# A six-layer network on one core: order of the delta-rule projections, layer ends summed over four blocks, and norms whose tiles VectorE takes two behind

## The edit

Three parts. (1) Delta rule: in each head's turn the next head's keys and queries come ahead of the two gates, in weights, in TensorE's pieces, in VectorE's takes and in ScalarE's silus; the first head's first value half is made whole before the recurrence of head 0, and the counts of pieces and takes are set anew. (2) Layer ends: in the latent-attention layer the outputs of heads 6 and 7 of the pairs, in the even layer the last two blocks of the convolution branch and the last group of the state-space branch, are one sum of four blocks per output tile; the other outputs move forward. (3) Norms: VectorE works the tiles two behind instead of one, with a third buffer for the squares ahead of the even layer, and the norms of the second pool layer and of the odd layer are `summed` too. Two hunks of bookkeeping for the new slots are left out.

```diff
@@ -430,14 +430,20 @@
...
                 emitted["vector"] = m + 1
-                if m:
+                if not summed and m:
                     lo(dve, m - 1)
                 if summed and m >= 2:
-                    dve.wait_ge(*ae.of(f"square {m - 1}"))
-                    if m > 2:
-                        dve.wait_ge(*ve.of(f"summed {m - 2}"))
-                    dve.tensor_tensor(Rt[:, :], sq[:, 0, :] if m == 2 else Rt[:, :], sq[:, (m - 1) % 2, :], ALU.add)\
-                       .then_inc(*ve.done(f"summed {m - 1}"))
+                    lo(dve, m - 2)
+                    add_square(dve, m - 2)
+
+            def add_square(dve, k):
+
+                if k:
+                    dve.wait_ge(*ae.of(f"square {k}"))
+                    if k > 1:
+                        dve.wait_ge(*ve.of(f"summed {k - 1}"))
+                    dve.tensor_tensor(Rt[:, :], sq[:, 0, :] if k == 1 else Rt[:, :], sq[:, k % 2, :], ALU.add)\
+                       .then_inc(*ve.done(f"summed {k}"))
@@ -482,6 +488,9 @@
...
                     tile_vector(dve, m)
+                if summed:
+                    lo(dve, KD - 2)
+                    add_square(dve, KD - 2)
                 lo(dve, KD - 1)
@@ -518,7 +527,7 @@
...
-            nv = norm(n, param(f"norm_g{(0, 3)[l]}"))
+            nv = norm(n, param(f"norm_g{(0, 3)[l]}"), l == 1)
             G = D * 2 // 4 // P
@@ -753,6 +762,7 @@
...
             sums = gp[:, 0, :, :]
+            pair = [stg[:, 0, 0:2, :], stg[:, 1, 0:2, :], gp[:, 1, :, :]]
@@ -772,7 +782,7 @@
...
             def out3_at(m):
-                return (S, 0, OUT3 + m // 4, m % 4)
+                return (S, 0, OUT3 + m // 2, m % 2)
             OUTA, OUTB, OUT3 = 49, 57, 65
@@ -805,42 +815,42 @@
...
                 dve.wait_ge(*ae.of(f"squares {m}"))
-                a = stg[:, 0, 0:2, :] if m == 1 else sums
+                a = pair[0] if m == 1 else sums
                 if m > 1:
                     dve.wait_ge(*ve.of(f"summed {m - 1}"))
-                dve.tensor_tensor(sums, a, stg[:, m % 2, 0:2, :], ALU.add).then_inc(*ve.done(f"summed {m}"))
+                dve.tensor_tensor(sums, a, pair[m % 3], ALU.add).then_inc(*ve.done(f"summed {m}"))
...
                     dve.tensor_tensor(gains[:, :], g1, g2, ALU.mult).then_inc(*ve.done("gains"))
-                if 2 <= m < KD - 1:
-                    summed(dve, m - 1)
-                if 1 <= m < KD - 1:
-                    dve.wait_ge(*before[m - 1])
-                    raw_lo(dve, m - 1)
+                if m >= 2:
+                    if m > 2:
+                        summed(dve, m - 2)
+                    dve.wait_ge(*before[m - 2])
+                    raw_lo(dve, m - 2)
...
                 act.wait_ge(*before[m])
-                if m >= 2:
-                    act.wait_ge(*ve.of(f"summed {max(1, m - 2)}"))
+                if m >= 3:
+                    act.wait_ge(*ve.of(f"summed {max(1, m - 3)}"))
                 if m < KD - 1:
-                    act.activation(stg[:, m % 2, 0, :], xT[:, m, :], ACT.Square, scale=math.sqrt(EPS))\
+                    act.activation(pair[m % 3][:, 0, :], xT[:, m, :], ACT.Square, scale=math.sqrt(EPS))\
                        .then_inc(*ae.done(f"scaled {m}"))
-                act.activation(stg[:, m % 2, 1, :], xT[:, m, :], ACT.Square, scale=g1[:, m:m + 1])\
+                act.activation(pair[m % 3][:, 1, :], xT[:, m, :], ACT.Square, scale=g1[:, m:m + 1])\
                    .then_inc(*ae.done(f"squares {m}"))
...
             def sums_tensor(pe):
-                last = (KD - 1) % 2
+                last = pair[(KD - 1) % 3]
                 pe.wait_ge(*ve.of(f"summed {KD - 2}"))
...
                 pe.wait_ge(*ae.of(f"squares {KD - 1}"))
-                pe.matmul(wbank(1), ones, stg[:, last, 1, :], start=False, stop=True)
+                pe.matmul(wbank(1), ones, last[:, 1, :], start=False, stop=True)
                 pe.wait_ge(*ve.of("scaled last"))
-                pe.matmul(wbank(3), ones, stg[:, last, 0, :], start=False, stop=True).then_inc(*te.done("norms"))
+                pe.matmul(wbank(3), ones, last[:, 0, :], start=False, stop=True).then_inc(*te.done("norms"))
@@ -869,8 +879,8 @@
...
                 dve.wait_ge(*before[KD - 1])
-                dve.wait_ge(*ve.of(f"summed {KD - 3}"))
-                dve.scalar_tensor_tensor(out=stg[:, (KD - 1) % 2, 0, :], in0=xT[:, KD - 1, :], scalar=EPS,
+                dve.wait_ge(*ve.of(f"summed {KD - 4}"))
+                dve.scalar_tensor_tensor(out=pair[(KD - 1) % 3][:, 0, :], in0=xT[:, KD - 1, :], scalar=EPS,
                                          in1=xT[:, KD - 1, :], op0=ALU.mult, op1=ALU.mult).then_inc(*ve.done("scaled last"))
@@ -1322,10 +1332,14 @@
...
+            def yb_rows(k):
+
+                return (xh[:, k, :], xl[:, k, :]) if k < 6 else (yh[:, k - 4, :], yl[:, k - 4, :])
+
             def ln_hi(act, k):
                 act.wait_ge(*ve.of(f"y {k}"))
-                act.wait_ge(*done(in_at(3, 5)))
-                act.activation(xh[:, k, :], conv31[:, k, :], ACT.Copy).then_inc(*ae.done(f"yb hi {k}"))
+                act.wait_ge(*done(in_at(3, 5) if k < 6 else OUTA + 7))
+                act.activation(yb_rows(k)[0], conv31[:, k, :], ACT.Copy).then_inc(*ae.done(f"yb hi {k}"))
@@ -1343,7 +1357,7 @@
...
                 dve.wait_ge(*ae.of(f"yb hi {k}"))
-                dve.tensor_tensor(xl[:, k, :], conv31[:, k, :], xh[:, k, :].bitcast(F32), ALU.subtract)\
+                dve.tensor_tensor(yb_rows(k)[1], conv31[:, k, :], yb_rows(k)[0].bitcast(F32), ALU.subtract)\
                    .then_inc(*ve.done(f"yb lo {k}"))
@@ -1398,9 +1412,11 @@
...
                 for m in range(KD):
-                    product(pe, S, 0, OUTB + m, 0, xh, xl, [ve.of(f"yb lo {k}") for k in range(KD)])
+                    product(pe, S, 0, OUTB + m, 0, xh, xl, [ve.of(f"yb lo {k}") for k in range(6)])
+                end = [[yb_rows(k)[a] for k in (6, 7)] + y_rows(3)[a] for a in range(2)]
                 for m in range(KD):
-                    product(pe, *out3_at(m), *y_rows(3), [ve.of(f"3 y lo {k}") for k in range(2)])
+                    product(pe, *out3_at(m), *end, [ve.of(f"yb lo {k}") for k in (6, 7)] +
+                            [ve.of(f"3 y lo {k}") for k in range(2)])
                     behind("tensor", pe, n, m)
@@ -1459,17 +1475,19 @@
...
                     if p == 5:
-                        for k in (4, 5, 6, 7):
+                        for k in (4, 5):
                             ln_hi(act, k)
...
                 hi_after(act, S, 0, OUTA + 7, True)
+                for k in (6, 7):
+                    ln_hi(act, k)
                 for m in range(KD):
...
                     behind("scalar", act, n, m)
-                    if m % 4 == 3:
-                        hi_after(act, S, 0, OUT3 + m // 4, True)
+                    if m % 2:
+                        hi_after(act, S, 0, OUT3 + m // 2, True)
@@ -1519,10 +1537,12 @@
...
                     if p == 8:
-                        for k in (4, 5, 6, 7):
+                        for k in (4, 5):
                             ln_lo(dve, k)
...
                 add_tile(dve, S, 0, OUTA + 7, 0, 7)
+                for k in (6, 7):
+                    ln_lo(dve, k)
                 for m in range(KD):
@@ -1719,6 +1739,7 @@
...
                 silu(act, QQ, 0)
+                hi_after(act, S, 0, in_at(0, V0), True)
                 q_square(act, 0)
@@ -1774,12 +1795,12 @@
...
                 yield from take_and_taps(dve, V1, i)
+                if i < H - 1:
+                    yield from take_and_taps(dve, K, i + 1)
+                    yield from take_and_taps(dve, QQ, i + 1)
                 for d in range(2):
...
                     yield
-                if i < H - 1:
-                    yield from take_and_taps(dve, K, i + 1)
-                    yield from take_and_taps(dve, QQ, i + 1)
                 for h, x in halves[i]:
@@ -1924,10 +1945,10 @@
...
-                hi = [in_at(i, V0)] if i == 0 else []
-                hi += [in_at(i, V1), z_at(i, 0), z_at(i, 1)]
+                hi = [in_at(i, V1)]
                 if i < H - 1:
                     hi += [in_at(i + 1, K), in_at(i + 1, QQ)]
+                hi += [z_at(i, 0), z_at(i, 1)]
                 hi += [at["out", h, x] for h, x in halves[i]]
@@ -1965,24 +1986,25 @@
...
                         silu(act, V1, i)
-                hi_after(act, S, 0, hi[2], True)
-                z_silu(act, i, 0)
-                hi_after(act, S, 0, hi[3], True)
-                z_silu(act, i, 1)
-                hi_after(act, S, 0, hi[4], True)
-                hi_after(act, S, 0, hi[5], True)
+                for j in hi[2:5]:
+                    hi_after(act, S, 0, j, True)
+                if i < H - 1:
+                    silu(act, K, i + 1)
+                    silu(act, QQ, i + 1)
+                for d in range(2):
+                    z_silu(act, i, d)
+                if i:
```

(72 more changed lines are left out.)

## What the kernel has to compute

```python
for i in range(4):                       # pool, gdn, mla, pool
    h = rmsnorm(x, norm_g[i]); x = x + mixer(h)
x = rmsnorm(x, final_g)
x = even_layer(x, ...)                   # SSD and a 31-tap convolution with a layer norm
x = odd_layer(x, ...)                    # differential attention

def gdn_mixer(h, w_in, conv_w, a_log, dt_bias, norm_g, w_out):
    proj = h @ w_in
    qkv, gate, b_raw, a_raw = split(proj)
    q, k, v = split(silu(causal_depthwise_conv(qkv, conv_w)))     # 4 taps
    q = l2norm(q) * DK ** -0.5; k = l2norm(k)
    beta = sigmoid(b_raw); g = -exp(a_log) * softplus(a_raw + dt_bias)
    o = chunk_gated_delta_rule(q, k, v, g, beta)                   # 8 heads
    o = rmsnorm(o, norm_g) * silu(gate)
    return o.reshape(B, S, GDN_V) @ w_out
```

## The kernel as it stood

| | |
|---|---|
| median of 3 runs | 2616.25 us (2616.12 to 2619.71) |
| the profiled execution | 2617.41 us, span 2615.6 us, granted clock 0.992 |
| TensorE busy | 2549.6 us (97%) |
| VectorE busy | 1601.2 us (61%) |
| ScalarE busy | 1027.4 us (39%) |
| GpSimd busy | 1162.6 us (44%) |
| DMA | 198.62 MB, 76 GB/s |

### Profiler output for the unedited kernel

How to read it: one execution, slowest core, us unless ns; L and a number is a source line. 1 busy time by engine, 2 the same in 40 slices (tenths; PEclk the granted TensorE clock), 3 DMA queues, 4 the chain that set the end, 5 groups by cost and what they waited for, 6 DMA issues and landing times.

```text
span 2615.6 us, 31966 instructions
## 1 busy us (share of the span) xinstructions
PE 2549.6 (97%) x11990; PEld 2007.2 (77%) x11990; DVE 1601.2 (61%) x2696; ACT 1027.4 (39%) x1610; POOL 1162.6 (44%) x1447
## 2 busy tenths in 40 slices
PE   8999989999999999999999999999999999999998
PEld 6888877888888877777777788887887776767776
DVE  5644665666766644434343556555998986367776
ACT  3222353444433353333333332224544657444442
POOL 5665533333333355333343265665554434433331
PEclk9999999999999999999999999999999999999999
DMA  3233211111111132222222122222222111221110
GB/s 137 97 101 101 97 63 57 57 57 57 57 57 57 49 106 81 71 71 75 79 79 79 57 99 89 88 97 98 97 96 75 64 49 63 91 72 57 65 62 35
DMA packets 58856, 198.62 MB, mean 76 GB/s; under 512 B 6992, under 2 KB 9552, under 8 KB 58704
## 3 DMA queue, kind: packets, MB, share of 16 engines
q1 hardware_dynamic: 55824, 192.90, 21.8%
q10 hardware_dynamic: 2880, 3.67, 0.5%
HBM read 192.09 MB, written 2.10 MB: 74 GB/s over the span
## 4 chain that ended last, share of the span: by engine, by line
PE 81%; DVE 11%; ACT 4%; issue 2%; DMA 0%; SPq 0%; DVEq 0%; ACTq 0%
PE psum L318 21%; PE psum L320 20%; PE psum L319 20%; DVE psum L943 4%; PE psum L1810 3%; PE psum L2624 1%; PE psum L2609 1%; PE psum L2627 1%; PE psum L3071 1%; DVE xT L505 1%; PE psum L1816 1%; ACT whi L280 1%; PE psum L3048 1%; PE psum L2600 1%; PE psum L445 1%
## 5 line engine op out<-in xcount | busy, mean ns | idle before, releaser
L295 POOL TENSOR_TENSOR wlo<-raw,whi 128x256 fp32r<-128x256 f32 x1436 | 1162.1, 841 | 1419.4 <-ACT whi L280 1418.8
L318 PE MATMUL psum<-xh,whi 128*128 128x512 f32 x1816 | 757.9, 417 | 8.0 <-DVE xl L426 5.5
L320 PE MATMUL psum<-xh,wlo 128*128 128x512 f32 x1816 | 711.7, 392 | 0.0
L280 ACT ACTIVATE whi<-raw 128x1024 fp32r<-128x1024 f32 (+1 forms) x367 | 379.0, 1036 | 846.7 <-PE psum L320 822.8
L319 PE MATMUL psum<-xl,whi 128*128 128x512 f32 x1816 | 710.3, 391 | 0.0
L318 PEld LDWEIGHTS psum<-xh,whi 128*128 128x128 f32 x1816 | 342.9, 189 | 93.6 <-issue 22.1
L319 PEld LDWEIGHTS psum<-xl,whi 128*128 128x128 f32 x1816 | 343.2, 189 | 74.5 <-issue 12.2
L320 PEld LDWEIGHTS psum<-xh,wlo 128*128 128x128 f32 x1816 | 342.0, 188 | 74.8
L505 DVE TENSOR_TENSOR xT<-psum,xT 128x512 f32<-128x512 f32 x240 | 160.9, 685 | 159.8 <-PE psum L320 159.7
L599 DVE TENSOR_TENSOR pool_u<-psum,R 128x512 f32<-128x512 f32 x32 | 22.1, 692 | 131.7 <-PE psum L320 131.6
L318 PE MATMUL psum<-pool_yh,whi 128*128 128x512 f32 x256 | 101.2, 396 | 0.0
(11 more groups left out here) (553 smaller groups left out, 4442.3 us busy)
## 6 DMA issues: line engine op xcount, KB each, us to landing
raw<-weights_dram SPq DMA_DIRECT2D x335, 512.0 KB, 3.2
raw<-weights_dram SPq DMA_DIRECT2D x32, 384.0 KB, 2.8
xin<-x_dram SPq DMA_DIRECT2D x4, 512.0 KB, 7.9
mla_xrot<-sq ACTq DMA_DIRECT2D x32, 64.0 KB, 2.0
out_dram<-y SPq DMA_DIRECT2D x4, 512.0 KB, 2.6
g_masks<-gdn_masks_dram ACTq DMA_DIRECT2D x1, 384.0 KB, 3.8
par<-params_dram SPq DMA_DIRECT2D x1, 326.5 KB, 4.0
mwork<-positions_dram ACTq DMA_DIRECT2D x1, 256.0 KB, 3.0
```

The lines of the kernel that those rows point to most:

```text
L280: act.activation(whi[:, q, 0:nk * nm * P], raw[:, q, 0:nk * nm * P], ACT.Copy).then_inc(hi_ready[q], 1)
L295: last = pool.tensor_tensor(wlo[:, q, part], raw[:, q, part], whi[:, q, part].bitcast(F32), ALU.subtract)
L318: pe.matmul(gbank(b), whi[:, q, c:c + P], h, start=k == 0, stop=False)
L320: done = pe.matmul(gbank(b), wlo[:, q, c:c + P], h, start=False, stop=k == nk - 1)
```

## Forecast, written ahead of the run

TensorE, busy for 97% of the span, was taken to bound the kernel. Terms of 10.2 + 6 + 3 + 3 + 1 = 23.2 us less gave a forecast of 2593 us, between 2583 and 2604 us.

## On the chip

The kernel now needs 1.4% less time.

The changed kernel takes 2577.86 us (median of 4 runs, 2577.63 to 2581.35) against 2616.32 us for the kernel before (4 runs): 38.5 us less, a ratio of 0.9855 with a 95% interval of 0.9841 to 0.987.

The account below looks back on a forecast made before the run.

Parts of the forecast that it names:

- Work removed: Norms of two layers: eight products of squares each become two, 12 fewer at 0.85 us on TensorE, 10.2 us won.
- the terms for VectorE two tiles behind: Layer ends: 3 us of the 5.5 us low-part waits, and 1 us of the 5.0 us ahead of the even layer.
- a little more: Whole kernel: gain slightly above 23.2 us if the clock recovers; no size given.
- The delta rule: Keys and queries ahead of gates save 6 us of waits for N; value product in the 342-368 us gap saves 3.
- The rival: VectorE's sums hold TensorE 5 us at each of four layer ends, head 0 loses 5.5: 2629 us; slower, chance 0.03.
- The other half: Delta rule, slower case: thinned head 0 gives its 5.5 us back with the turns unchanged.

Follow-up runs that it names:

- the whole norm part alone: Kernel before plus VectorE two tiles behind and both further norms summed on VectorE, with two-block output tiles and the old delta-rule order: 2594.3 us, ratio 0.9906.

## Review

### Why the prediction was right in direction and too small in size

The main cause of the measured 38.5 us is that TensorE waits less for VectorE at the layer ends and in the delta rule, with less time at the lower clock that came with these waits, and makes 12 products fewer. It came in three nearly separate parts: VectorE working two tiles behind took 13.2 us off when put in alone, the delta rule's new order 12.7 us alone, and the two further norms summed on VectorE 11.8 us (undone alone in the changed kernel). The longer sums took off nothing alone (0.4 us, inside its interval). Together that is 38.1 us; each figure has an interval of 2.5 to 4 us to either side.

- **Work removed: right.** The forecast took 12 products of squares at 0.85 us of pitch from TensorE, 10.2 us. The after trace has them gone and one still costs 0.86 us; putting them back costs 11.8 us.
- **The steps that failed: the terms for VectorE two tiles behind.** The forecast counted 3 us of the 5.5 us that TensorE waited for the norms' low parts, and 1 us of the 5.0 us ahead of the even layer, the latter because VectorE's work per tile looked as heavy as TensorE's. Alone the second tile of distance took off 13.2 us, so the two terms were short by 9.2 us, which is 60% of the whole miss of 15.3 us. VectorE's work is as heavy as the forecast said (2.89 us a tile afterwards, against TensorE's 2.80), but it was not what set VectorE's pace. VectorE added a tile, then stood idle for 0.86 to 1.31 us until ScalarE had read that tile, and only then went on, so tiles came every 4.12 us ahead of the even layer and every 3.47 us at the end of the delta-rule layer. The idle time ended with ScalarE's high part of the tile (the first half of the operand split) at the delta rule's end, and with its square, the wait that the forecast named, ahead of the even layer. Two behind, VectorE's next work is ready, and the two waits shrink to 0.4 and 1.4 us, 8.7 us less.
- **The clock had no term in the sum.** The forecast named it only as "a little more". At the two layer ends with these waits TensorE's granted clock had stood at its lower level of 1.2 GHz for 3.3 and 3.4 us. With the waits gone these stretches show 1.00, in every kernel with VectorE two behind and in none with one. At half speed that is worth up to 3.3 us, and 8.7 + 3.3 = 12.0 us of the 13.2 are found. The Trainium skill, in TensorE: Matmul & The Clock Gate, section "What's actually happening", says that a monitor passes fewer clock pulses according to how busy the array has been recently; the traces agree, the low level came with waits of 5.0 and, in two pieces, 4.1 us and went when they did. Over the whole span the mean granted clock rose from 0.992 to 0.995, an estimated 16 us less at the lower level and up to 8 us of time; it fits TensorE's busy time, which fell by 20.3 us where the removed products make up 10.2.
- **The delta rule: mechanism right, size short by 3.7 us.** The forecast had 6 us from the next keys and queries ahead of the gates and 3 us from the first value product in the gap at the layer's start. N is the matrix that VectorE makes from a head's keys and on which the head's first dependent products wait; the wait for it at head 1 fell from 6.2 to 1.7 us. But the clock had dropped there too, and the turn after it took 66.67 us with a clock of 0.97 against 64.67 at 1.00, another 2.0 us that had no term in the sum; and the turns of heads 5 and 6 became 1.3 us shorter each, without the 1.5 us of issue gaps that TensorE showed in them. The gap at the layer's start was filled in part and in part moved: TensorE's idle time from R (the norm's last step) to head 0's N fell by 2.3 us (6.4 to 4.1 with the new order alone), not by the whole gap, for it now waits 4.0 us for head 0's N instead of 2.0. The chain through VectorE and ScalarE up to N did not get shorter (25.8 us before, 27.0).
- **The rival did not come, but half of it was real.** The forecast named VectorE, loaded with more sums, as the way to slower. With the two norms summed and VectorE still one tile behind the kernel took 2626.98 us, 10.2 us more than before: TensorE waited 15.2 us for low parts, 4.8 us at each of the two new ends, close to the 5 us that the forecast gave an end. (Its sum for four ends counts anew the 4.1 and 5.0 us that two of them cost already.) The other half did not come: head 0, with 24 products fewer between its steps, gave nothing back: with the new order alone TensorE's idle time between head 0's N and head 1's fell from 6.2 to 1.8 us. The added distance is what turned this into a gain: the same two norms two behind took 9.3 us off (2603.6 to 2594.3 us) even at output tiles of two blocks.
- **The longer sums.** Alone they did nothing that can be told. Beside the norms they may be worth some: the whole norm part alone took 2594.3 us; less the 12.7 us of the order that would be 2581.6 us, and the changed kernel with the longer sums stands at 2577.86. No run took only the longer sums out of the changed kernel, and 3.7 us is no more than the interval of the figures that it is worked out from. The traces of these two kernels show where they differ outside the delta-rule layer: 1.3 us less from the latent attention's R to the second pool layer's (564.0 to 562.7) and 3.0 us less from the even layer's R to the odd layer's (448.6 to 445.6), that is, in the two stretches whose ends have the longer sums; the last stretch is 1.3 us longer (331.3 to 332.6), and the one ahead of the even layer is equal. TensorE's waits for low parts go from 2.0 to 0.4 us.

### What to carry to other kernels

When an engine in a chain of tiles looks fully loaded, take its pitch from start to start and subtract its instructions: here 1.31 of 4.12 us was a round trip to another engine and back for the tile just made, which one more tile of distance, with a third buffer for the squares, removed without removing any work (whether the buffer was needed was not tried). Do that before giving the engine more to do: the same two added sums cost 10.2 us at one tile of distance and gave 9.3 us at two. And count a wait of TensorE of some microseconds with the clock behind it: compare the granted clock of the stretch after the wait, not only the wait.

### What the runs showed of the hardware

Not expected: the same VectorE instruction, which adds a 128x512 float32 square to the running sum, takes 0.68 us in one tile and 1.22 us in another of the same kernel. By the rows of the kernel before, the six short ones overlap no GpSimd instruction, and each of the six long ones overlaps for 0.66 to 0.69 us the one in which GpSimd makes low parts of weights. Overlap alone is not enough: with the whole norm part alone, four that lie beside the same GpSimd instruction between 1488 and 1495 us still take 0.68 us. What decides between the two was not tried.

And the clock's price: 3.3 to 4.0 us of work at the lower level with or behind each of three waits of 4 to 6 us, some 5 us of the gain that no row of waits shows.
